# Second head of each dilated pair handled one step after the first instead of two

**Profiler page.** The page is one execution under the profiler, slowest core; times in us unless marked ns, Lnnn a source line. Parts: engine busy times, 40 slices in busy tenths (PEclk is TensorE's granted clock), DMA queues, the critical chain, the costliest instruction groups (busy, mean ns, idle before and its releaser), DMA issues.

```text
span 621.0 us, 8854 instructions
## 1 busy us (share of the span) xinstructions
PE 609.0 (98%) x3161; PEld 507.4 (82%) x3161; DVE 383.4 (62%) x604; ACT 316.2 (51%) x532; POOL 50.6 (8%) x46
## 2 busy tenths in 40 slices
PE   8999999999999999999999999999999999999995
PEld 7887787888888888888888787788888888888884
DVE  2864665597765575655488465757875565655634
ACT  3755566656453543535184545664763544535422
POOL 1420121010000000000114000400100000000001
PEclk9999999999999999999999999999999999999999
DMA  8953334328746646465156434332586546465201
GB/s 311 327 194 101 114 136 136 93 94 275 248 172 193 212 146 236 159 210 195 68 177 231 136 122 150 94 110 69 173 300 208 199 155 240 146 207 199 101 0 69
DMA packets 58651, 104.08 MB, mean 168 GB/s; under 512 B 1745, under 2 KB 34817, under 8 KB 58625
## 3 DMA queue, kind: packets, MB, share of 16 engines
q1 hardware_dynamic: 57712, 102.31, 49.0%
q10 hardware_dynamic: 912, 1.43, 0.6%
HBM read 102.69 MB, written 1.05 MB: 167 GB/s over the span
## 4 chain that ended last, share of the span: by engine, by line
PE 85%; DVE 4%; issue 4%; ACT 3%; POOL 2%; DMA 1%; SPq 0%; POOLq 0%; ACTq 0%; DVEq 0%
PE psum L883 19%; PE psum L758 16%; PE psum L759 15%; PE psum L760 15%; PE psum L885 10%; PE psum L828 2%; DVE w_lo L512 1%; PE psum L765 1%; POOL roped L328 1%; PE psum L845 1%; PE psum L844 1%; PE psum L843 1%; DMA raw<-in_w_in 1%; ACT w_hi L377 1%; PE psum L864 1%
## 5 line engine op out<-in xcount | busy, mean ns | idle before, releaser
L512 DVE TENSOR_TENSOR w_lo<-raw,w_hi 128x1024 fp32r<-128x1024 f32 (+1 forms) x192 | 231.2, 1239 | 53.7 <-ACT w_hi L377 53.7
L377 ACT CAST w_hi<-raw 128x1024 fp32r<-128x1024 f32 x192 | 190.6, 1048 | 8.7 <-DMA raw<-in_w_in 8.0
L883 PE MATMUL psum<-xt,w_hi 128*128 128x512 f32 x512 | 182.2, 398 | 0.0
L885 PE MATMUL psum<-xt,w_lo 128*128 128x256 f32 x512 | 143.7, 281 | 0.0
L758 PE MATMUL psum<-w_hi,ot_hi 128*128 128x512 f32 x320 | 127.1, 397 | 0.0
L759 PE MATMUL psum<-w_lo,ot_hi 128*128 128x512 f32 x320 | 125.0, 391 | 0.0
L760 PE MATMUL psum<-w_hi,ot_lo 128*128 128x512 f32 x320 | 124.7, 390 | 0.0
L883 PEld LDWEIGHTS psum<-xt,w_hi 128*128 128x128 f32 x512 | 96.2, 188 | 23.4
L885 PEld LDWEIGHTS psum<-xt,w_lo 128*128 128x128 f32 x512 | 96.7, 189 | 1.2
L758 PE MATMUL psum<-w_hi,xt 128*128 128x512 f32 x192 | 80.6, 420 | 0.6 <-POOL w_lo L334 0.6
L457 ACT COPY up_cross<-psum 128x512 f32<-128x512 f32 x32 | 18.8, 588 | 122.0 <-PE psum L885 122.0
(11 more groups left out here) (79 smaller groups left out, 488.8 us busy)
## 6 DMA issues: line engine op xcount, KB each, us to landing
raw<-in_w_up SPq DMA_DIRECT2D x32, 1024.0 KB, 5.6
raw<-in_w_down SPq DMA_DIRECT2D x32, 1024.0 KB, 6.8
raw<-in_w_in SPq DMA_DIRECT2D x22, 1024.0 KB, 5.5
raw<-in_w_out SPq DMA_DIRECT2D x8, 1024.0 KB, 4.9
raw<-in_w_in SPq DMA_DIRECT2D x4, 512.0 KB, 5.4
x<-in_x SPq DMA_DIRECT2D x1, 512.0 KB, 4.5
x<-in_x ACTq DMA_DIRECT2D x1, 512.0 KB, 8.8
final_gain<-in_final_norm SPq DMA_DIRECT2D x1, 512.0 KB, 5.9
```

What stands on the lines that cost most here:

```text
L377: act.copy(w_hi[:, slot, part], raw[:, slot, part]).then_inc(hi_done, 1)
L512: dve.tensor_tensor(w_lo[:, slot, part], raw[:, slot, part], w_hi[:, slot, part].bitcast(F32), ALU.subtract).then_inc(split_done, 1)
L883: pe.matmul(out, w_hi[:, slot, cols], xt[:, k, :, :].rearrange("p a b -> p (a b)"), start=k == 0, stop=False)
L885: last = pe.matmul(out[:, SEQ:2 * SEQ], w_lo[:, slot, cols], xt[:, k, 0, :], start=False, stop=k == KT - 1)
```

**Old kernel.**

| what | value |
|---|---|
| median time of three runs | 622.01 us |
| the profiled execution: span in the trace | 621.0 us |
| PE matmul busy | 609.0 us, 98% |
| PE weight load busy | 507.4 us, 82% |
| DVE busy | 383.4 us, 62% |
| ACT busy | 316.2 us, 51% |
| POOL busy | 50.6 us, 8% |
| share of PE in the chain that ended last | 85% |
| granted PE clock, all 40 slices | 9 tenths or more |
| copy of turned q or k on ACT (`k_t`, L421, in the chain) | 0.58 us |
| starts of neighbouring matmuls in a step (67.92, 68.15, 68.39 us) | about 0.23 us apart |

**Task.**

```python
def hybrid_layer(x, ...):
    h = rms_norm(x, attn_norm)
    qa, ka, va, qd, kd, vd = jnp.split(h @ w_in, ...)      # 8 heads of 64 each
    # RoPE on qa, ka, qd, kd
    out_a = rms_norm(merge_heads(moba_attention(qa, ka, va)), moba_out_norm)
    out_d = rms_norm(merge_heads(dilated_attention(qd, kd, vd)), dil_out_norm)
    x = x + jnp.concatenate([out_a, out_d], axis=-1) @ w_out
    h = rms_norm(x, mlp_norm)
    return x + jnp.square(jax.nn.relu(h @ w_up)) @ w_down
```

**Modification.** One table changes. For head `h` below 8, `QK_AT` put heads 0 to 7 at steps 23, 25, 27, 29, 31, 33, 35, 37; it now puts them at 23, 24, 27, 28, 31, 32, 35, 36. The tables worked out from it follow: the turns of the probabilities move from 25, 27, ..., 39 to 25, 26, 29, 30, 33, 34, 37, 38, the products with v from 26, 28, ..., 40 to 26, 27, 30, 31, 34, 35, 38, 39, and the normalised output of heads 0 to 3 and 4 to 7 from 32 and 40 to 31 and 39. The scores of a pair are still made at the first head's step. Heads 8 to 15 stay.

```diff
-QK_AT = {23 + 2 * h if h < 8 else 38 + h: h for h in range(N_HEADS)}
+QK_AT = {23 + 4 * (h // 2) + h % 2 if h < 8 else 38 + h: h for h in range(N_HEADS)}
 PT_AT = {s + 2: h for s, h in QK_AT.items()}
 PV_AT = {s + 3: h for s, h in QK_AT.items()}
 QKT_AT = {12: 0, 13: 1, 20: 2, 21: 3, 38: 4, 40: 5, 44: 6, 47: 7}
 O_AT = {s: h // 4 for s, h in PV_AT.items() if h % 4 == 3}
```

**Outcome.** Slower: a run takes 1.1% more time than it did.

The changed kernel takes 629.11 us (four runs, 628.61 to 629.41) where the kernel before takes 622.02 us: 1.0109 times as long (95% interval 1.0096 to 1.0121), 7.1 us more. The profiled execution took 629.41 us with a span of 627.6 us.

What follows compares the result with a forecast made beforehand. PE was taken to bound the kernel; 3.6 + 0.9 - 0.8 = 3.7 us a layer, 7.4 in two, lowered to 6.5 over, gave 628.5 us, between 623.5 and 631.

Steps and rivals of the forecast that it cites:

- That PE bounds these steps, so that every wait adds to the end: From 44 to 100 us PE's only wait is 0.8 us, so every new wait of PE adds to the end.
- A wait of 0.9 us in each of four pairs: At the second head's turn PE waits 0.9 us for the first head's copy on ACT; 3.6 us a layer.
- A turn of q just ahead of head 7's turn in the same bank: At step 38 PE also waits for a 0.58 us copy with its handovers, an estimated 0.9 us a layer.
- 0.8 us a layer given back at head 5: PE's wait before head 5's turn goes, since DVE masks before the rope products; about 0.8 us a layer.
- The sum, 7.4 us, and the 0.9 us taken off it: 3.6 + 0.9 - 0.8 = 3.7 us a layer, 7.4 in two; likeliest 6.5 over, ACT perhaps casting earlier elsewhere.
- The other side: ACT has cast before the bank is wanted, copy waits vanish, 0.8 us a layer regained: 620.5 us; faster had chance 0.11.

**Why the prediction was right.**

The main cause of the 7.1 us is the order of work on ACT. The change puts the second head's exponential ahead of a 1.03 us weight cast and of the copy of the first head's turned probabilities. That copy comes late, and PE, which has almost no slack here, waits for it in all four pairs of both layers. With the cast alone moved behind the copy the kernel took 621.68 us in place of 629.11. With the second head's exponential put back behind the copy, and the cast left where it was, it took 624.38.

DVE has a part in it, which the prediction counted and no run took apart. At heads 4 and 5 ACT idles 0.89 us for the second head's mask, because DVE subtracts a low part (1.22 us) ahead of it. By these rows the copy would have ended at about 72.8 us without that, and PE wanted the bank at 73.00: an estimate. At heads 0 and 1 ACT doesn't idle, since copies of v fill the time, and PE waits all the same (0.76 and 1.02 us).

Point by point:

- **That PE bounds these steps, so that every wait adds to the end.** Right. In the changed kernel and the six variants of it, the length of the stretch from the first scores to the turn of the dilated output moved with the measured time. In the changed kernel this stretch, of both layers together, took 6.5 us longer and the span 6.6.
- **A wait of 0.9 us in each of four pairs, 3.6 us a layer.** Right in mechanism and size. The eight idle times are 0.76, 1.04, 0.62, 0.66 and 1.02, 0.61, 0.61, 0.66 us, mean 0.75; with the 0.17 us that each hides, since matmuls overlap, PE loses 0.92 us on average. At heads 4 and 5, which the forecast had worked out, it lost 0.78: the copy ended 5.26 us after PE began the step behind the scores, where 5.46 was forecast, since neighbouring instructions overlap by up to 0.1 us, on DVE and on ACT. The mean is lifted by two waits of over 1 us that the forecast didn't foresee, so its hitting 0.9 is in part luck. When PE wants the bank was forecast to 0.01 us (4.59 against 4.58), but from parts that don't fit singly: a turn takes 0.24 us from its start to the next and not 0.45, and the first matmuls behind the scores and behind the turn take 0.1 us more each. In the last pair the wait came one turn earlier than forecast, before the turn of q. The profile put six of these waits down to "issue", and only the ACT rows beside them showed the copy ending 0.1 us ahead of the turn.
- **A turn of q just ahead of head 7's turn in the same bank, 0.9 us a layer.** Right: the changed kernel idles 0.77 us there in each layer, and with that turn one step later the same stretch was shorter by 2.0 us in two layers.
- **0.8 us a layer given back at head 5, where DVE masked it behind rope products.** The wait vanished as foreseen; with the overlap it had cost 0.98 us. Its cause was only half told. The rope products did stand ahead of the mask, but 0.65 us of the wait is a DVE instruction that took 0.82 us in place of 0.17 beside POOL's sum of these same products (shown in the last section). Without that, the products' own time on DVE leaves about 0.3 us.
- **The sum, 7.4 us, and the 0.9 us taken off it.** The sum was close to the 7.1 measured. The reduction to 6.5, because ACT might be early with its cast in other pairs, had no row behind it: ACT can't start the cast before the second head's exponential in its own order, and no pair was spared. The result, 629.11 us, lies nearer to the full sum (629.4) than to the 628.5.
- **The other side: ACT has the cast behind it and the kernel takes 620.5 us.** That is what the kernel does once the order is put right. With the cast behind the copy and the turn of q moved from step 38 to 39 it took 619.71 us. The earlier handling of the second head isn't bad in itself.

One assumption failed on the way, in an experiment and not in the prediction: that PE, left at its old steps while ACT and DVE have the new order, would find the copy done. That kernel took 625.57 us. The first head's product with v needs the same copy one step after the turn, and waited up to 1.01 us for it; with the cast moved too it took 620.79 us.

ACT's strict order is what makes this work out as it does. The Trainium skill, "PSUM — Partial Sum Buffer", section "Engine vs sequencer instructions", says that the queues of ScalarE, VectorE and GpSimdE are strict FIFO. The trace agrees: the turned probabilities of head 4 lay in PSUM from 71.77 us, and their copy began only at 73.22, behind the second head's exponential and the cast that stand ahead of it in ACT's program (the records of cast and copy overlap by 0.1 us).

**What to carry to other kernels.**

When a table moves one piece of work to another step, write out for each in-order engine what it now stands ahead of, and add up what lies between a result and the copy that frees its buffer. A short copy that PE needs belongs ahead of bulk work with slack: here moving four casts per layer behind a 0.47 us copy was worth 7.4 us. List all readers of such a copy, not just the next writer of its buffer, and take the loss of a wait as the idle time plus the overlap that it breaks (0.17 us here).

**What the runs showed of the hardware.**

A tiny DVE instruction was held up until a GpSimd (POOL) sum beside it had ended. Before the change, the 128x2 scaling that makes head 5's bias stood behind rope products and the mask, and ran beside the second of two 128x512 sums on POOL, from the timeline of that kernel:

```profile
70.16 2.56 POOL L328 TENSOR_TENSOR roped<-rope_a,rope_b 128x512 f32<-128x512 f32 x2 [28.87 <-DVE rope_b L554]
...
70.93 0.41 DVE L554 TENSOR_TENSOR rope_b<-psum,rope_r 128x256 f32<-128x256 f32 x1
...
71.26 0.28 DVE L602 CUSTOM_DVE_ANT_0 scores<-psum,masks 128x128 f32<-128x128 f32 x1
...
71.93 0.82 DVE L609 TENSOR_SCALAR row_bias<-row_max 128x2 f32<-128x2 f32 x1
```

It took 0.82 us where the median of its line is 0.169, and ended with the POOL sum (72.75 and 72.72 us). That made 0.65 us of the 0.81 us for which PE stood idle before it turned head 5. The rope product at 70.93, which reads one of its inputs from PSUM, took 0.41 us beside POOL as its like at 69.67 had done before POOL started. In the changed kernel the masking runs ahead of the rope products, and no instance of the line takes over 0.171 us. There it is POOL that loses: its second sum starts at about 74.0, just after a 128x1024 subtraction of two SBUF tensors has started on DVE, and takes 2.26 us where the first took 1.28.

```profile
72.72 3.52 POOL L328 TENSOR_TENSOR roped<-rope_a,rope_b 128x512 f32<-128x512 f32 x2 [31.14 <-DVE rope_b L554]
```

```profile
73.82 1.26 DVE L512 TENSOR_TENSOR w_lo<-raw,w_hi 128x1024 fp32r<-128x1024 f32 x1
```

The Trainium skill, "SBUF — State Buffer", section "Who interferes with whom", says that DVE and GpSimd share a port pair under an exclusive lock, that a DVE instruction contends for it when both of its inputs are in SBUF or when it runs in a two-port mode, and that in such a mode the one that comes second is blocked for the whole instruction of the first. The times of both cases agree with the lock and with who came first; whether the 128x2 scaling ran in such a mode no trace here shows. No run here took the POOL work away, so the lock as the cause is read from the times and not shown by an experiment.
